# Latent attention heads: where the next head's three key chunks stand in the order of work

## The chip, the cores and the metric

The kernel runs on one core of a Trainium2 chip. The metric is the device time in microseconds of one execution on that core; the time shown for a kernel is the median of several runs. A core has five engines that work side by side, each through its own list of instructions in order, and wait for one another by semaphores: TensorE (PE in the profile: matmuls and transposes; PEld is its weight load), VectorE (DVE), ScalarE (ACT), GpSimd (POOL) and SyncE (SP), which issues most of the DMAs. Matmul results land in PSUM, eight banks of 512 columns, from which ScalarE and VectorE take them.

## The reference

The program is one inference step of a two-layer streaming encoder with a prompt of 16 + 1024 rows and a sample of 32 rows. The first layer is a forgetting attention of 8 heads. The second is a multi-head latent attention (MLA) of 8 heads, and the change concerns it alone:

```python
def mla_expand(c, w_ukv):
    kv = (c @ w_ukv).reshape(c.shape[:2] + (B_HEADS, QK_NOPE + V_HEAD))
    return kv[..., :QK_NOPE], kv[..., QK_NOPE:]

def mla_core(q_nope, q_rope, k_nope, k_rope, v, mask):
    logits = (jnp.einsum('bqhn,bkhn->bhqk', q_nope, k_nope)
              + jnp.einsum('bqhr,bkr->bhqk', q_rope, k_rope)).astype(jnp.float32) * MLA_SCALE
    if mask is not None:
        logits = jnp.where(mask, logits, NEG)
    p = jax.nn.softmax(logits, axis=-1).astype(v.dtype)
    return jnp.einsum('bhqk,bkhv->bqhv', p, v)
```

So each head has keys of its own, made from the shared latent `c` by a product with the head's part of `w_ukv`. The result is gated (SiLU of another projection), projected and added to the residual stream; a final RMSNorm follows. All is float32.

## The kernel before

Every product is made in three passes: each operand is split into a rounded part (`hi`) and a residual (`lo`), and TensorE adds hi x hi, hi x lo and lo x hi in one PSUM bank (`three_pass`, L77). The rounding is a ScalarE copy out of the bank, and the residual is a VectorE subtraction that reads the bank again. Only when the residual is done is the bank free.

The latent attention works head by head (h = 0 to 7) and in each head through eight query tiles of 128 rows (i = 0 to 7). A tile i sees i + 2 blocks of 128 keys. Its steps are:

- `scores(h, i)`: TensorE makes the logits in banks 0 to 2; VectorE adds the mask and takes the maximum (`row_max`), ScalarE takes the exponential (`exp`), VectorE scales the rows (`rescale`).
- `turn_probs(h, i)`: TensorE transposes the probabilities in groups of up to four blocks, alternately into banks 3 and 4; ScalarE rounds each group (`mla_pT_hi`) and VectorE takes its residual (`mla_pT_lo`), after which the bank is free. Tiles 5 and 6 have two groups, tile 7 has three (four, four and one block).
- `values(h, j)`: the product of transposed probabilities and values for two tiles, in bank 5. `values(h, 3)` needs all groups of tile 7.

Between these steps stand the projections, in banks 6 and 7 by turns, in the order written out by `projection_order` (L1674): value blocks for a pair of heads (in even heads), the head's gate in three chunks, and three chunks K0, K1 and K2 of the next head's keys, each 348 keys wide and six matmuls long. A key chunk is rounded into `mla_key_hi` and its residual goes to `mla_key_lo`. A chunk waits until its bank's last user has its residual done; K2 uses the bank of K0. The function `keys_due(h, i)` (L1669) says at which tile which key chunk stands. It is read by the loops of TensorE (L2434), ScalarE (L2539) and VectorE (L2695), so that the three keep one order, and by `projection_order`, from which the bank numbers come.

TensorE's order is written out by hand. At tile i it issues the scores of tile i + 1 (at tile 7 those of the next head's tile 0), then a values product if one is due, the value blocks, the first two groups of turns if i is odd, the gate chunk, the key chunks, and then all turns if i is even, or the third group if i is 7. Before the change K0 stands at tile 6, ahead of that tile's turns, and K1 and K2 stand at tile 7, between the second and the third group of its turns. The next head's first scores need K0 only, and the scores of its third tile (i = 2) need K1 and K2. The last head makes no keys. GpSimd splits the next key weights in `split_keys`, once K2 has been computed; SyncE loads them.

Of the kernel before, what the change touches and what calls it, by code (L numbers as in the profile page):

```python
# [27 lines left out]
HEADS = 8  # L28
# [1639 lines left out]

def keys_due(h, i):  # L1669

    return {6: [0], 7: [1, 2]}.get(i, []) if h + 1 < HEADS else []


def projection_order():  # L1674

    order = [("K", 0, c) for c in range(3)] + [("G", 0, c) for c in range(3)]
    for h in range(HEADS):
        for i in range(8):
            order += [("V", h // 2, b) for b in value_blocks(h, i)]
            order += [("G", h, c) for c in gate_due(h, i)]  # L1680
            order += [("K", h + 1, c) for c in keys_due(h, i)]
    return order


def latent_attention(nc, m, dram):
# [19 lines left out]
    with ExitStack() as st:  # L1705
# [532 lines left out]
        def _(pe):  # L2238
# [175 lines left out]
            for h in range(HEADS):  # L2414
                for i in range(8):
                    if h == i == 0:
                        value_block(0, value_blocks(0, 0)[2])
                        turn_probs(0, 0, TURNS_ALL)
                        continue
                    if i < 7:  # L2420
                        scores(h, i + 1)
                    elif h + 1 < HEADS:
                        scores(h + 1, 0)
                    if i == 0 and h:
                        values(h - 1, 3)
                    elif i in (2, 4, 6):
                        values(h, i // 2 - 1)
                    for t in value_blocks(h, i):
                        value_block(h // 2, t)
                    if i % 2:  # L2430
                        turn_probs(h, i, TURNS_FIRST)
                    for c in gate_due(h, i):
                        gate_chunk(h, c)
                    for c in keys_due(h, i):  # L2434
                        key_chunk(h + 1, c)
                    if i % 2 == 0:
                        turn_probs(h, i, TURNS_ALL)
                    elif i == 7:
                        turn_probs(h, i, TURNS_LAST)
# [3 lines left out]
        def _(act):  # L2443
# [83 lines left out]
            for h in range(HEADS):  # L2527
                for i in range(8):
                    if i == 6 and h + 1 < HEADS:
                        split_query(h + 1)  # L2530
                    if i % 2:
                        turn_probs(h, i, TURNS_FIRST)
                    if i < 7:
                        exp(h, i + 1)
                    elif h + 1 < HEADS:
                        exp(h + 1, 0)
                    for t in value_blocks(h, i):
                        value_block(h // 2, t)
                    for c in keys_due(h, i):  # L2539
                        key_chunk(h + 1, c)  # L2540
                    if i % 2 == 0:
                        turn_probs(h, i, TURNS_ALL)
                    elif i == 7:
                        turn_probs(h, i, TURNS_LAST)
                    for c in gate_due(h, i):
                        gate_chunk(h, c)
# [488 lines left out]
```

## Time and profile before

| | us |
|---|---|
| median of 3 runs | 1402.99 |
| lowest and highest run | 1400.26, 1404.56 |
| the profiled execution | 1408.59 |
| its span, first to last instruction | 1406.7 |
| TensorE busy in the span | 1315.9 |
| VectorE busy | 701.9 |
| POOL busy | 530.2 |
| ScalarE busy | 433.1 |
| the heads of the latent attention | about 906 to 1265 |

The profile is of one execution, and all its times are microseconds from the first instruction. Busy time of TensorE is counted to the modelled end of each matmul; successive matmuls overlap, so that the distance of two starts, not the duration in a row, is what one costs in a stream. A timeline row with "x8" merges eight instructions. Brackets at a row's end give the idle time of its engine before it and the instruction that ended it; "issue" stands where the profile shows none.

### The profile page before, as it was taken

The page shows a single profiled execution, that of the slowest core. Times are in us where ns is not written, and L with a number is a line of the kernel's source. Part 1 is how long each engine was busy: PE and PEld are TensorE (multiplying, and loading weights), DVE is VectorE, ACT ScalarE, POOL GpSimd, SP SyncE. Part 2 cuts the span into 40 slices and gives each one's busy share as a digit, 9 for nine tenths or more (in the row PEclk, how much of TensorE's full clock was granted, in tenths as well). Part 3 has the DMA queues.
Part 4 walks back from the last instruction along what each step waited for, and adds up shares of the span by engine and source line. Part 5 has one row for each costly group of instructions (what it writes and reads, how often), then busy time and mean ns, then how long its engine had stood idle before and what let it go on. Part 6 is the DMA issues. An engine that isn't in the chain of part 4 may idle for free. (4 is left out here: it accounts for less than half of the span.)

```text
span 1406.7 us, 21758 instructions
## 1 busy us (share of the span) xinstructions
PE 1315.9 (94%) x8651; PEld 1272.1 (90%) x8651; DVE 701.9 (50%) x1347; ACT 433.1 (31%) x820; POOL 530.2 (38%) x568
## 2 busy tenths in 40 slices
PE   7989999999999999989999998899999999996996
PEld 6988999999999999979999997789999999986995
DVE  5445563346344544463334587265666656553113
ACT  5312332223223322251113223243444434432101
POOL 7434252625172516154576555403122222101640
PEclk9999999999999999999999999899999999998997
DMA  5221221222122111043232167502321122006313
GB/s 203 87 82 50 72 72 53 89 72 72 50 92 71 55 64 66 25 165 131 108 106 77 50 190 261 153 13 63 74 60 39 46 63 63 12 13 213 110 51 138
DMA packets 53201, 122.21 MB, mean 87 GB/s; under 512 B 12352, under 2 KB 26816, under 8 KB 52848
## 3 DMA queue, kind: packets, MB, share of 16 engines
q1 hardware_dynamic: 50672, 112.08, 24.2%
q0 software_dynamic: 2432, 8.78, 2.3%
q8 instruction: 67, 1.10, 0.3%
q14 instruction: 30, 0.25, 0.1%
HBM read 81.69 MB, written 36.40 MB: 84 GB/s over the span
## 5 line engine op out<-in xcount | busy, mean ns | idle before, releaser
L81 PE MATMUL psum<-act,fox_slot_hi 128*128 128x358 f32 (+1 forms) x552 | 184.9, 335 | 10.1 <-DVE act L956 10.1
L82 PE MATMUL psum<-act,fox_slot_hi 128*128 128x358 f32 (+1 forms) x552 | 181.2, 328 | 0.0
L83 PE MATMUL psum<-act,fox_slot_lo 128*128 128x358 f32 (+1 forms) x552 | 181.0, 328 | 0.0
L1270 POOL TENSOR_SCALAR fox_rows<-fox_f_keys,fox_f_query 128x144 f32<-128x144 f32 (+3 forms) x64 | 50.5, 789 | 183.3 <-PE psum L687 183.1
L81 PEld LDWEIGHTS psum<-act,fox_slot_hi 128*128 128x128 f32 x552 | 105.3, 191 | 11.7 <-DVE act L956 11.6
L82 PEld LDWEIGHTS psum<-act,fox_slot_hi 128*128 128x128 f32 x552 | 105.2, 191 | 0.0
L83 PEld LDWEIGHTS psum<-act,fox_slot_lo 128*128 128x128 f32 x552 | 105.0, 190 | 0.0
L855 ACT ACTIVATE fox_pT_hi<-psum 128x512 fp32r<-128x512 f32 (+3 forms) x112 | 52.3, 504 | 103.3 <-PE psum L687 103.3
L833 ACT ACTIVATE fox_rows<-fox_rows,fox_neg_max 128x144 f32<-128x144 f32 (+3 forms) x64 | 50.6, 791 | 105.0 <-DVE fox_neg_max L1031 104.0
L81 PE MATMUL psum<-fox_slot_hi,act 128*128 128x256 f32 (+1 forms) x288 | 81.7, 284 | 0.0
L82 PE MATMUL psum<-fox_slot_lo,act 128*128 128x256 f32 (+1 forms) x288 | 81.5, 283 | 0.0
L83 PE MATMUL psum<-fox_slot_hi,act 128*128 128x256 f32 (+1 forms) x288 | 81.5, 283 | 0.0
L1567 PE MATMUL psum<-end_o_hi,end_w_hi 128*128 128x358 f32 (+1 forms) x192 | 64.3, 335 | 14.3 <-DVE end_o_lo L1633 11.5
L1063 DVE TENSOR_TENSOR fox_pT_lo<-psum,fox_pT_hi 128x512 fp32r<-128x512 f32 (+3 forms) x112 | 60.7, 571 | 22.3 <-ACT fox_pT_hi L855 21.3
L1256 POOL TENSOR_TENSOR fox_slot_lo<-fox_stage,fox_slot_hi 128x1024 fp32r<-128x1024 f32 x28 | 69.3, 2477 | 2.3
L2483 ACT ACTIVATE mla_pT_hi<-psum 128x512 fp32r<-128x512 f32 (+3 forms) x112 | 52.6, 504 | 55.1 <-PE psum L2315 54.7
L2621 DVE TENSOR_TENSOR mla_pT_lo<-psum,mla_pT_hi 128x512 fp32r<-128x512 f32 (+3 forms) x112 | 60.6, 571 | 10.8 <-ACT mla_pT_hi L2483 10.3
L81 PE MATMUL psum<-mix_o_hi,w_hi 128*128 128x358 f32 (+1 forms) x192 | 63.3, 330 | 2.1 <-POOL w_lo L1297 2.1
L81 PE MATMUL psum<-act,mla_g_hi 128*128 128x358 f32 (+1 forms) x192 | 64.3, 335 | 0.0
L1568 PE MATMUL psum<-end_o_lo,end_w_hi 128*128 128x358 f32 (+1 forms) x192 | 64.1, 334 | 0.0
L1569 PE MATMUL psum<-end_o_hi,end_w_lo 128*128 128x358 f32 (+1 forms) x192 | 63.7, 332 | 0.0
L82 PE MATMUL psum<-mix_o_lo,w_hi 128*128 128x358 f32 (+1 forms) x192 | 63.1, 329 | 0.0
(391 smaller groups left out, 3998.8 us busy)
## 6 DMA issues: line engine op xcount, KB each, us to landing
fox_x<-in_xT SPq DMA_DIRECT2D x8, 536.0 KB, 9.1
out<-fox_key SPq DMA_DIRECT2D x8, 536.0 KB, 2.7
mix_resid<-in_xT SPq DMA_DIRECT2D x8, 536.0 KB, 4.0
resid_b<-mix_resid SPq DMA_DIRECT2D x8, 536.0 KB, 2.9
q_nope<-mla_nope SPq DMA_DIRECT2D x8, 536.0 KB, 4.5
mla_query<-q_nope SPq DMA_DIRECT2D x8, 536.0 KB, 5.8
end_o_in<-gated_b SPq DMA_DIRECT2D x8, 536.0 KB, 3.6
end_resid<-resid_b SPq DMA_DIRECT2D x8, 536.0 KB, 3.6
```

Source lines behind the costliest of these rows:

```text
L81: pe.matmul(out, lh, rh, start=start and k == 0, stop=False)
L82: pe.matmul(out, lh, rl, start=False, stop=False)
L83: last = pe.matmul(out, ll, rh, start=False, stop=stop and k == n - 1)
L833: act.activation(row, row, ACT.Exp, scale=-1.0, bias=neg_max[:, n % 4:n % 4 + 1], accum_out=row_sum[:, n % 4:n % 4 + 1]).then_inc(exp_done, 1)
L855: act.activation(pT_hi[:, k:k + n, P * (i % 2):P * (i % 2) + P], PT[b][:, 0:P * n].rearrange("p (a b) -> p a b", b=P), ACT.Copy).then_inc( ...
L1063: dve.tensor_tensor(pT_lo[:, k:k + n, cols], PT[b][:, 0:P * n].rearrange("p (a b) -> p a b", b=P), pT_hi[:, k:k + n, cols].bitcast(F32), A ...
L1256: pool.tensor_tensor(lo, src, hi.bitcast(F32), ALU.subtract).then_inc(job_split, 1)
L1567: pe.matmul(out, w_hi[q][:, k, :], o_hi[:, k, col:col + w], start=k == 0, stop=False)
L1568: pe.matmul(out, w_hi[q][:, k, :], o_lo[:, k, col:col + w], start=False, stop=False)
L1569: last = pe.matmul(out, w_lo[q][:, k, :], o_hi[:, k, col:col + w], start=False, stop=k == KT - 1)
L2483: act.activation(pT_hi[:, k:k + n, P * (i % 2):P * (i % 2) + P], PT[b][:, 0:P * n].rearrange("p (a b) -> p a b", b=P), ACT.Copy).then_inc( ...
L2621: dve.tensor_tensor(pT_lo[:, k:k + n, cols], PT[b][:, 0:P * n].rearrange("p (a b) -> p a b", b=P), pT_hi[:, k:k + n, cols].bitcast(F32), A ...
```

## The change

One line of `keys_due`: K1 and K2 are listed at tile 6 with K0, and no longer at tile 7.

```diff
 def keys_due(h, i):
 
-    return {6: [0], 7: [1, 2]}.get(i, []) if h + 1 < HEADS else []
+    return {6: [0, 1, 2]}.get(i, []) if h + 1 < HEADS else []
```

Through the loops this moves both chunks on TensorE, ScalarE and VectorE, for h = 0 to 6. On TensorE they come directly behind K0 and ahead of tile 6's turns (which are issued last at an even tile); on ScalarE and VectorE their rounding and residuals come directly behind K0's, ahead of those of tile 6's turns. The order of the projections among themselves stays as it was.

## Rows read from the trace of the kernel before

**Rows 1.** Busy time over the whole span, from the page: us (share), instructions.

```profile
PE 1315.9 (94%) x8651; PEld 1272.1 (90%) x8651; DVE 701.9 (50%) x1347; ACT 433.1 (31%) x820; POOL 530.2 (38%) x568
```

**Rows 2.** Busy time by stretch, heads 5 and 6: length, then PE, PEld, DVE, ACT, POOL; granted clock, DMA.

```profile
1129.40:1171.10 41.70, 40.47 (x277) 38.75 (x276) 26.46 (x62) 16.92 (x38) 11.82 (x18) 1.00 0.21 57
1171.10:1219.40 48.30, 46.42 (x330) 45.20 (x330) 29.74 (x70) 19.89 (x46) 9.73 (x16) 1.00 0.19 49
```

**Rows 3.** Who waited for whom, TensorE, 906 to 1262 us: sum, times, longest.

```profile
PE psum L81 <- DVE mla_pT_lo L2621: 6.3, 8, 0.9
...
PE psum L81 <- issue: 1.9, 7, 0.3
```

**Rows 4.** Timeline, TensorE, boundary from head 5 to 6: start, duration, instruction.

```profile
1164.26 0.32 PE L81 MATMUL psum<-mla_c_hi,mla_kw_hi 128*128 128x348 f32 x1
...
1165.22 1.03 PE L2315 MATMUL psum<-ident,mla_probs 128*128 128x128 f32 x8
1166.53 0.36 PE L81 MATMUL psum<-mla_key_hi,mla_query_hi 128*128 128x256 f32 x1 [0.28 <-issue]
...
1167.32 1.16 PE L2315 MATMUL psum<-ident,mla_probs 128*128 128x128 f32 x8
1168.24 0.40 PE L81 MATMUL psum<-mla_c_hi,mla_kw_hi 128*128 128x348 f32 x1
...
1170.24 0.27 PE L2315 MATMUL psum<-ident,mla_probs 128*128 128x128 f32 x1
...
1170.86 0.29 PE L2302 MATMUL psum<-mla_rope_k_lo,mla_rope_q 128*128 128x272 f32 x1
1171.91 0.36 PE L81 MATMUL psum<-mla_pT_hi,mla_value_hi 128*128 128x256 f32 x1 [0.77 <-DVE mla_pT_lo L2621]
```

**Rows 5.** Timeline, ScalarE and VectorE, the same boundary.

```profile
1165.42 0.46 ACT L2453 ACTIVATE mla_key_hi<-psum 128x348 fp32r<-128x348 f32 x1 [0.89 <-PE psum L83]
...
1165.91 0.52 DVE L2558 TENSOR_TENSOR mla_key_lo<-psum,mla_key_hi 128x348 fp32r<-128x348 f32 x1
1166.48 1.29 DVE L2621 TENSOR_TENSOR mla_pT_lo<-psum,mla_pT_hi 128x512 fp32r<-128x512 f32 x2
...
1168.62 1.29 DVE L2621 TENSOR_TENSOR mla_pT_lo<-psum,mla_pT_hi 128x512 fp32r<-128x512 f32 x2 [0.62 <-ACT mla_pT_hi L2483]
...
1170.01 0.30 DVE L2609 TENSOR_SCALAR mla_probs<-mla_probs,mla_row_inv 128x144 f32<-128x144 f32 x1
1170.22 0.52 DVE L2558 TENSOR_TENSOR mla_key_lo<-psum,mla_key_hi 128x348 fp32r<-128x348 f32 x1
...
1171.38 0.28 DVE L2621 TENSOR_TENSOR mla_pT_lo<-psum,mla_pT_hi 128x128 fp32r<-128x128 f32 x1
```

**Rows 6.** Timeline, last head, which has no key chunks.

```profile
1257.76 1.29 DVE L2621 TENSOR_TENSOR mla_pT_lo<-psum,mla_pT_hi 128x512 fp32r<-128x512 f32 x2 [0.84 <-ACT mla_pT_hi L2483]
...
1258.60 0.45 PE L2315 MATMUL psum<-ident,mla_probs 128*128 128x128 f32 x1 [0.97 <-DVE mla_pT_lo L2621]
...
1259.94 0.55 PE L81 MATMUL psum<-mla_pT_hi,mla_value_hi 128*128 128x256 f32 x1 [0.89 <-DVE mla_pT_lo L2621]
```

**Rows 7.** Timeline, key chunk behind value blocks, head 4.

```profile
1121.96 0.92 DVE L2565 TENSOR_TENSOR mla_value_lo<-psum,mla_value_hi 128x256 fp32r<-128x256 f32 x2
...
1122.52 0.39 PE L81 MATMUL psum<-mla_c_hi,mla_kw_hi 128*128 128x348 f32 x1 [0.52 <-DVE mla_value_lo L2565]
```

**Rows 8.** Busy time by stretch; PEclk is the third number from the end.

```profile
739.00:743.00 4.00, 2.29 (x14) 2.33 (x15) 0.16 (x1) 2.32 (x2) 2.33 (x8) 1.00 0.33 80
743.00:750.00 7.00, 7.00 (x45) 7.00 (x44) 4.42 (x3) 3.61 (x6) 4.11 (x4) 1.00 0.75 260
931.00:1255.00 324.00, 313.13 (x2180) 301.97 (x2179) 202.11 (x471) 134.21 (x299) 65.49 (x104) 1.00 0.18 47
1254.40:1258.40 4.00, 1.93 (x16) 1.37 (x13) 3.10 (x7) 2.21 (x4) 0.00 (x0) 1.00 0.10 33
1258.50:1265.20 6.70, 5.71 (x26) 5.47 (x27) 0.84 (x2) 0.28 (x1) 0.00 (x0) 0.50 0.01 4
```

## The prediction

> **What bounds the kernel now.** I read the busy shares first: TensorE works 94% of the span, twice the share of any other engine [rows 1]. The chain that ended last follows only the last 1% of the span, so it says nothing about the latent heads. I went on to the busy time by stretch. A latent head without value blocks takes 41.70 us with 40.47 us of TensorE in it, one with them 48.30 with 46.42; VectorE has 26 to 30 us and ScalarE 17 to 20 [rows 2]. TensorE is the bound, so time is lost or won only where TensorE stands still or starts again. The view of who waited for whom lists those places: between 906 and 1262 us the longest sum, 6.3 us in 8 waits, is the probabilities-times-values product waiting for the last residual of the transposed probabilities; another 1.9 us in 7 waits falls on the next head's first scores [rows 3]. The changed chunks stand in those same seven boundaries between heads, so I read one boundary instruction by instruction [rows 4, 5].
>
> In these rows the reader should follow two points, which I call E (the end of the issue of the key chunk, where the seventh tile's turns begin: 1165.22) and S (the eighth tile's first turns: 1167.32), and V (the last values product of the head: 1171.91). Today K0 runs before E, K1 and K2 between the eighth tile's second and third group of turns. E to S is 2.10, S to V 4.59, together 6.69 us. The seven boundaries repeat this pattern, and the rows of one stand for them; the one behind head 4 has its three points at 1123.56, 1125.66 and 1130.20, so 2.10 and 4.54. It has value blocks in front, the shown one has none.
>
> **What is moved.** Twelve matmuls (K1 and K2, 128x348) on TensorE, two rounds on ScalarE (0.46 us each) and two residuals on VectorE (0.52 each), per boundary, seven times. No instruction is added or removed, no DMA is issued by the step, and the order of uses of the two projection banks stays K0, K1, K2, so no bank number changes. POOL's split of the following head's key weights waits for K2, so it may go earlier, but POOL stands then at its wait for the head's last values product; SP's key load is behind it. Both cost nothing. The new place is ahead of the turns of tile 6, since an even tile issues its key chunks before its turns; the words "behind the seventh tile's turns" don't describe what the loops do.
>
> **First part, E to S: K1 and K2 now stand in front, and K2 gets a wait.** K1 takes 0.96 us (K0: 1164.26 to 1165.22, six matmuls) [rows 4]. K2 goes to K0's bank, and that is free only when K0's residual is done: 1165.91 + 0.52 = 1166.43 [rows 5]. K1's issue ends at 1165.22 + 0.96 = 1166.18. TensorE's start after such a residual is 0.1 to 0.14 later: 1166.53 against 1166.43 in these rows, and K0 at 1122.52 after a value residual that ended at 1121.96 + 0.42 (half the merged row) [rows 7]. So K2 starts at about 1166.55, 0.37 late, and its first matmul after a stop costs 0.08 more (K1 and K2 took 1168.24 to 1170.24, 2.00 us against 2 x 0.96) [rows 4]. K2's issue ends at 1166.55 + 1.04 = 1167.59. The turns of tile 6 begin there: 2.37 us later than today. With value blocks in front (even heads) the same count holds: K0's round and residual follow its product at the same distances. This wait has no row of its own. Its bounds are 0 (K1 stood still between its neighbours with no wait) and the 0.52 us of K0 behind the value block [rows 7]; 0.37 + 0.08 is my value, worked out from the neighbouring rows.
>
> Behind K2, the distance to S does not shrink. Today S is set by ScalarE and VectorE: K0 is rounded 0.20 after E, its residual starts at E + 0.69, the first residual of the tile's turns at E + 1.26 and takes half of 1.29, and the eighth tile's turns need its bank: E + 2.10 [rows 5, 4]. After the change K2 stands in exactly K0's place ahead of these, and both engines are through with K1 (residual done near 1167.4) before K2 is full (near 1167.75). So S = 1167.59 + 2.10 = 1169.69. The stop of 0.28 before the next head's first scores [rows 4] goes, since K0's residual is old by then, but what it released was not on the path: the same bank wait at S is late next.
>
> **Second part, S to V: the cover of two waits is taken away.** Today K1 and K2 fill 2.00 us between the second and the third group of turns. The third group needs the bank of the first, whose residual starts at S + 1.30 (1168.62) and lasts about 0.65 [rows 5]. The last head has no key chunks and shows what remains: residual at 1257.76, third group at 1258.60, which is S + 2.14, after 0.97 us of idle TensorE [rows 6]. I take that. Then the third group is rounded (ScalarE has only the next head's small exponential before it, 144 columns) and VectorE must first finish the next head's rescale: 1170.01 is S + 2.69, 0.30 long, its follower began at S + 2.90 [rows 5]. The last residual, 0.28, ends at S + 3.18, and today V comes 0.25 after that end (1171.38 + 0.28 to 1171.91). V = S + 3.43, where today it is S + 4.59 with two key residuals queued ahead of the last one. The saving is 1.16 us. Bounds: third group to V is at least about 0.75 (the scores issued between, 1170.24 to near 1171.0) and at most today's 1.67; I take 1.29, close to the last head's 1.34 (1258.60 to 1259.94).
>
> **Sum.** New E to V: 2.37 + 2.10 + 3.43 = 7.90 us. Against 6.69 that is +1.21 on the three boundaries behind odd heads; against 6.64 it is +1.26 on the four behind even heads. 3 x 1.21 + 4 x 1.26 = 8.7 us. Nothing behind V takes it back, as TensorE runs nearly without a stop there. Lowest (no wait at K2, 0.75 to V): +0.22 and +0.27, 1.7 us in all. Highest (0.52 at K2, today's 1.67): about +1.75, 12.2 us. The profiled execution took 1408.59 us (span 1406.7), so the changed one should show about 1417.3; the median of the runs is 1402.99, 0.4% lower, and the same addition gives **1411.7 us**.
>
> **Rivals.**
> *1. The two stops simply go, and the kernel is faster.* Mechanism: at each boundary the stop of 0.28 disappears and the key residuals no longer delay the last residual, so the 0.77 before V goes as well [rows 4]; 7 x 1.05 = 7.4 us, 1395.6 us. For it: these are the largest regular waits of the stage [rows 3]. Against it: it needs K2's bank free when K1 ends and the third group's bank free right behind the second; the last head shows 0.97 idle there [rows 6]. It decides where the two new stops together (I count 0.37 and 0.97) stay under 1.05 us.
> *2. Stops overlap or later slack swallows them.* If the wait at K2 is near zero and V follows at the lower bound, the loss is the 1.7 us above: 1404.7 us, no change that can be told. For it: ScalarE and VectorE are half idle [rows 2]. Against: at this place they work in strict turn, one item at a time, and I know of no row with such slack.
> *3. The clock falls at the boundaries.* In the last head TensorE was busy 1.93 of 4.00 us across those stops, at granted clock 1.00, and for the following 6.70 us the clock was 0.50, the 1.2 GHz level [rows 8]. The changed boundary has in the 4 us behind S about 1.16 + 0.91 + 0.57 = 2.64 us of work (turns; third group with the scores; values from V). Another stretch with 2.29 of 4.00 kept 1.00, and so did the 7.00 behind it [rows 8]. The boundary lies between the two, nearer to the one that kept it. If it falls at each boundary, half of 6.7 us is lost each time: 7 x 3.35 = 23 us more, 1435 us; if at one or two, 1415 to 1418.
> The Trainium skill, "TensorE: Matmul & The Clock Gate", section "A second HAM failure mode: psum-queue depth-cycling", speaks for rival 3: short idle spells between groups of matmuls that cycle through PSUM banks are enough to make the clock swing. By that rule the time would be that rival's; this trace agrees for the last head, and disagrees for today's seven boundaries, which have two such spells each at clock 1.00.
>
> **How the numbers follow.** A measurement of this kernel can tell about 0.3%, 4.2 us, from no change. Forecast: 0.72. Rival 1: 0.07. Rival 2: 0.13, mostly because both of my estimates would have to be at their lower ends. Rival 3 at most boundaries: 0.08. So faster 0.07, same 0.13, slower 0.80. The forecast's own range is 1408 to 1416. The whole range reaches down toward rival 2 and up past the upper bound with one or two falls of the clock: 1405 to 1419.
>
> **What would show it.** Right: in the profile after, K2 starts some 0.2 us (idle) behind K1 with the key residual as releaser; idle of about 0.4 before the eighth tile's first turns, about 1.0 before its third group, 0.4 before the values product; the 0.28 before the next head's scores gone; seven heads each longer by 1.2 us, the last head and everything outside the latent heads the same. Wrong: the third group starting right behind the second (rival 1), a distance from E to V near 6.8 (rival 2), or a granted clock under 1.00 between 931 and 1255 us, where it is 1.00 in the boundaries read (rival 3).

## The result and the profile after

| | before | changed |
|---|---|---|
| median, us | 1403.37 | 1412.19 |
| lowest to highest | 1400.26 to 1407.66 | 1409.75 to 1413.80 |
| profiled execution (its span) | 1408.59 (1406.7) | 1413.54 (1411.8) |

The ratio of the changed kernel to the one before is 1.006, with an interval from 1.0044 to 1.0076: 8.8 us slower by the medians. The forecast was 1411.7, an addition of 8.7.

The page of the changed kernel shows TensorE with the same work in a longer span (against [rows 1]):

```profile
PE 1316.6 (93%) x8651; PEld 1271.8 (90%) x8651; DVE 701.3 (50%) x1347; ACT 434.4 (31%) x820; POOL 531.6 (38%) x568
```

Who waited for whom on TensorE, over the same heads as [rows 3] (sum in us, times, longest):

```profile
PE psum L2315 <- DVE mla_pT_lo L2621: 12.4, 16, 1.3
...
PE psum L81 <- DVE mla_pT_lo L2621: 3.5, 8, 0.9
...
PE psum L81 <- DVE mla_key_lo L2558: 0.9, 6, 0.2
```

The turns' wait for residuals is new as a large entry: 12.4 us in 16 waits, two of them in the last head as before and two at each of the seven boundaries. The values product's wait has shrunk from 6.3 to 3.5 us, the "issue" entry of 1.9 us is gone, and waits for a key residual stand in its place: 0.15 us idle before K2 at all seven boundaries, of which this view lists six.

The boundary from head 5 to 6 on TensorE, which answers to [rows 4] (start, duration, instruction, and in brackets the idle time before it with what ended it):

```profile
1166.79 0.32 PE L81 MATMUL psum<-mla_c_hi,mla_kw_hi 128*128 128x348 f32 x1
...
1169.02 0.42 PE L81 MATMUL psum<-mla_c_hi,mla_kw_hi 128*128 128x348 f32 x1 [0.15 <-DVE mla_key_lo L2558]
...
1170.09 1.04 PE L2315 MATMUL psum<-ident,mla_probs 128*128 128x128 f32 x8
...
1172.19 1.16 PE L2315 MATMUL psum<-ident,mla_probs 128*128 128x128 f32 x8 [0.47 <-DVE mla_pT_lo L2621]
1174.33 0.30 PE L2315 MATMUL psum<-ident,mla_probs 128*128 128x128 f32 x1 [0.97 <-DVE mla_pT_lo L2621]
...
1175.63 0.36 PE L81 MATMUL psum<-mla_pT_hi,mla_value_hi 128*128 128x256 f32 x1 [0.38 <-DVE mla_pT_lo L2621]
```

And on ScalarE and VectorE, which answers to [rows 5]:

```profile
1168.45 0.52 DVE L2558 TENSOR_TENSOR mla_key_lo<-psum,mla_key_hi 128x348 fp32r<-128x348 f32 x1
...
1170.29 0.46 ACT L2453 ACTIVATE mla_key_hi<-psum 128x348 fp32r<-128x348 f32 x1 [0.92 <-PE psum L83]
...
1170.78 0.52 DVE L2558 TENSOR_TENSOR mla_key_lo<-psum,mla_key_hi 128x348 fp32r<-128x348 f32 x1 [0.86 <-ACT mla_key_hi L2453]
1171.36 1.29 DVE L2621 TENSOR_TENSOR mla_pT_lo<-psum,mla_pT_hi 128x512 fp32r<-128x512 f32 x2
...
1175.09 0.28 DVE L2621 TENSOR_TENSOR mla_pT_lo<-psum,mla_pT_hi 128x128 fp32r<-128x128 f32 x1
```

The reader can walk the new boundary. K1's issue ends at about 1168.71 (1166.79 and twice 0.96), K2 starts at 1169.02 when K0's residual (1168.45 + 0.52) is done, tile 6's turns start at 1170.09. Then the chain of K2's round, K2's residual and the turns' first residual leads to tile 7's first turns at 1172.19; the third group follows after 0.97 us of idle, V after 0.38.

Not all of the loss is idle time in the rows. From K0 to V, summed over the seven boundaries, the time went from 53.85 to 62.10 us and TensorE's busy time in it from 46.53 to 48.31. So 6.5 of the 8.25 us are idle, and 1.8 are counted as busy around the stops: K2 starts 0.31 late with only 0.15 marked idle, since the last matmul before a stop has its full duration in the rows and nothing overlaps its end.

### The profile page after: what moved, and what is told of

It is laid out like the page before. It is cut to its first block and busy times, and to the rows that moved or that the text cites. A ratio compares the mean times of both kernels' runs of the same rounds, so it can differ in the third digit from the quotient of the medians.

```text
span 1411.8 us, 21758 instructions
## 1 busy us (share of the span) xinstructions
PE 1316.6 (93%) x8651; PEld 1271.8 (90%) x8651; DVE 701.3 (50%) x1347; ACT 434.4 (31%) x820; POOL 531.6 (38%) x568
## 5 line engine op out<-in xcount | busy, mean ns | idle before, releaser
L2315 PE MATMUL psum<-ident,mla_probs 128*128 128x128 f32 x352 | 52.6, 277 | 12.4 <-DVE mla_pT_lo L2621 12.4
```

Of the source, the lines that this page charges most:

```text
L2315: last = pe.transpose(PT[b][:, P * s:P * s + P], probs[n % 2][:, P * k:P * k + P], ident[:, :])
```

## The experiments

All distances below come from the traces. "K0 to V" is the time from K0's first matmul to the start of the head's last values product, averaged over the seven boundaries; the sum over the seven is compared with 53.85 us in the kernel before. The timed ratio is against the kernel before, run on the same chip; the medians given with each experiment are of that pair, so medians of different experiments are not compared.

| kernel | K0 to V, forecast | K0 to V, trace | sum against before | ratio, interval |
|---|---|---|---|---|
| before | | 7.69 | | |
| changed | 8.86 | 8.87 | +8.25 | 1.0060 (1.0044 to 1.0076) |
| e1_k1_moved | 7.90 | 7.90 | +1.46 | 1.0023 (1.0004 to 1.0042) |
| e2_behind_turns | 7.84 | 7.77 | +0.54 | 1.0023 (1.0005 to 1.0041) |
| e3_last_between | 6.91 | 6.96 | -5.16 | 0.9968 (0.9947 to 0.9989) |
| e4_spread | 6.84 | 6.80 | -6.26 | 0.9959 (0.9939 to 0.9980) |
| e6_own_bank | 8.46 | 8.44 | +5.20 | 1.0029 (1.0014 to 1.0045) |
| e7_vector_order | 6.67 | 6.68 | -7.07 | 0.9948 (0.9932 to 0.9964) |
| e8_rounds_behind | 7.14 | 7.17 | -3.68 | 0.9973 (0.9957 to 0.9989) |

(Where an expectation counts from E, 0.96 for K0 is added here; K0 behind value blocks takes 1.04.)

**Half the change.** Only K1 goes to tile 6.

```diff
-    return {6: [0], 7: [1, 2]}.get(i, []) if h + 1 < HEADS else []
+    return {6: [0, 1], 7: [2]}.get(i, []) if h + 1 < HEADS else []
```

> Half the change: K1 goes to tile 6, K2 stays between the second and third group of tile 7. Theory A (each boundary pays for a bank wait in front and for the lost cover behind): with E the start of tile 6's turns without K1, K1 adds 0.96 and meets no bank wait; tile 7's turns start 2.10 behind K1's end; K2 alone nearly covers the third group's wait (0.1 us idle instead of 0.97), but the last residual stands behind K2's, so the values product comes about 3.9 behind S. E to V = 0.96 + 2.10 + 3.88 = 6.94 against 6.69: +0.25 per boundary, +1.8 us in all, about 1405. Theory B (only the uncovered third group costs): no loss or up to 0.1 per boundary, 1403 to 1404. Theory C (only the chunks set in front cost, in proportion): half of the change's loss, +4.4 us, 1407.8.

Median 1405.59 against 1401.68. TensorE and VectorE at the boundary from head 5 to 6 (K1's issue ends at 1166.13):

```profile
1166.13 1.04 PE L2315 MATMUL psum<-ident,mla_probs 128*128 128x128 f32 x8
...
1168.24 1.16 PE L2315 MATMUL psum<-ident,mla_probs 128*128 128x128 f32 x8 [0.47 <-DVE mla_pT_lo L2621]
...
1170.37 0.30 PE L2315 MATMUL psum<-ident,mla_probs 128*128 128x128 f32 x1
...
1171.14 0.51 DVE L2558 TENSOR_TENSOR mla_key_lo<-psum,mla_key_hi 128x348 fp32r<-128x348 f32 x1
1171.57 0.28 DVE L2621 TENSOR_TENSOR mla_pT_lo<-psum,mla_pT_hi 128x128 fp32r<-128x128 f32 x1
...
1172.11 0.36 PE L81 MATMUL psum<-mla_pT_hi,mla_value_hi 128*128 128x256 f32 x1 [0.81 <-DVE mla_pT_lo L2621]
```

From the end of K1 to tile 7's turns it is 1168.24 - 1166.13 = 2.11; the third group starts 2.13 behind them with no idle marked, and the values product waits for the last residual behind K2's (1171.14, then 1171.57). So one chunk is enough to cover the third group's wait; before the change the second one was not needed there. The trace puts the loss at 0.21 per boundary, forecast 0.25. The time alone would also allow theory C's 4.4 us (its interval runs to 1.0042, 5.9 us); the trace does not, with 0.21 per boundary where C wants 0.63. Theory B's "up to 0.1" is not there either.

**Both chunks behind the seventh tile's turns,** on all three engines. The loops get a second function, `keys_late`, read behind a tile's last turns:

```diff
-    return {6: [0], 7: [1, 2]}.get(i, []) if h + 1 < HEADS else []
+    return {6: [0]}.get(i, []) if h + 1 < HEADS else []
+def keys_late(h, i):
+    return {6: [1, 2]}.get(i, []) if h + 1 < HEADS else []
...
                     elif i == 7:
                         turn_probs(h, i, TURNS_LAST)
+                    for c in keys_late(h, i):
+                        key_chunk(h + 1, c)
```

> K0 ahead of tile 6's turns as before, K1 and K2 behind them on all three engines. K2 then finds K0's residual done, the chunks cover the wait for tile 6's residuals, and nothing covers the third group of tile 7. Theory A: turns 0.86, K1 and K2 1.92, scores 0.6, S at E + 3.45 with no stop before it, then V at S + 3.43: 6.88 against 6.69, +0.19 per boundary, +1.3 us in all, 1404.7; idle of 0.97 before the third group still there, idle before K2 and before tile 7's first turns gone. Theory B (the whole loss is the uncovered third group): as slow as the changed kernel, +8.8, 1412. Theory C (only what stands in front costs): the saving behind S stays, so -1 per boundary, 1396.

Median 1404.16 against 1401.68. TensorE:

```profile
1157.82 0.32 PE L81 MATMUL psum<-mla_c_hi,mla_kw_hi 128*128 128x348 f32 x1
...
1158.78 1.03 PE L2320 MATMUL psum<-ident,mla_probs 128*128 128x128 f32 x8
...
1162.16 1.04 PE L2320 MATMUL psum<-ident,mla_probs 128*128 128x128 f32 x8
1164.26 0.30 PE L2320 MATMUL psum<-ident,mla_probs 128*128 128x128 f32 x1 [1.07 <-DVE mla_pT_lo L2630]
...
1165.57 0.36 PE L81 MATMUL psum<-mla_pT_hi,mla_value_hi 128*128 128x256 f32 x1 [0.38 <-DVE mla_pT_lo L2630]
```

Tile 6's turns to tile 7's: 3.38 us (forecast 3.45) with no idle before the latter, though K1 and K2 stand in between. The uncovered third group is there in full (1.07 idle), and the whole boundary still costs only 0.08 more than before. So the uncovered wait alone does not explain the changed kernel's 8.25 us: theory B falls. Theory C falls too, as it wanted 1396. The same two chunks, set behind tile 6's turns in place of ahead of them, save 7.7 us of the 8.25 (62.10 against 54.39 in the sums). The timed ratio's interval begins at 1.0005, 0.7 us, a little above what the boundaries show; what the rest of the median's 2.5 us is, these runs do not tell.

**K2's wait taken away.** The changed kernel, with K2 in bank 5:

```diff
-                if nth:
+                if h and c == 2:
+                    pe.wait_ge(out_ready, 4 * h - 1)
+                elif nth:
                     pe.wait_ge(proj_free[b], nth)
...
-                three_pass(pe, PJ[b][:, 0:W3],
+                three_pass(pe, (O if h and c == 2 else PJ[b])[:, 0:W3],
```

ScalarE and VectorE read the same bank for it, and `values(h, 3)` waits for its residual.

> The changed kernel, with K2 written to bank 5 (the values bank, free after tile 6's values product is taken) and not to K0's bank, so that it has no reason to wait for K0's residual. Theory A: the stop before K2 (0.15 us idle, a start 0.31 late and 0.08 slower) goes and, as the chain K2 round, residuals, tile 7's first turns hangs on K2's end, S and V come 0.39 earlier: K0's start to V 8.46 where the changed kernel has 8.85, -2.7 us against it, about 1409.5. Theory D (S is set by the queue of the three key chunks on VectorE and ScalarE, not by K2's end): S and V stay, 8.85, the stop only moves to tile 7's first turns, 1412.

Median 1408.76 against 1404.63. TensorE:

```profile
1166.58 0.32 PE L81 MATMUL psum<-mla_c_hi,mla_kw_hi 128*128 128x348 f32 x1
...
1169.46 1.04 PE L2317 MATMUL psum<-ident,mla_probs 128*128 128x128 f32 x8
...
1171.56 1.16 PE L2317 MATMUL psum<-ident,mla_probs 128*128 128x128 f32 x8 [0.47 <-DVE mla_pT_lo L2626]
...
1174.95 0.36 PE L81 MATMUL psum<-mla_pT_hi,mla_value_hi 128*128 128x256 f32 x1 [0.33 <-DVE mla_pT_lo L2626]
```

From K0's start to the start of tile 6's turns it is 2.88, three times 0.96; in the changed kernel it is 3.30 (1166.79 to 1170.09). It arrives whole at V: 8.37 at this boundary against 8.84, and 0.37 to 0.57 less at each of the seven, 0.44 on average (3.05 us in all). S stays 2.10 behind the end of K2, and so hangs on K2's end, not on the queue of three chunks (forecast 8.46, mean 8.44): theory D falls. The bank wait is then 0.44 of the 1.18 us that a boundary lost. The other 0.74 is the order alone: at this boundary S comes 4.98 behind K0's start where it came 3.06 before the change, later by the 1.92 us of the two chunks, and V follows S after 3.39 in place of 4.59, sooner by only 1.20.

**What stood ahead of the last residual.** TensorE as before; on ScalarE and VectorE K2's round and residual stand behind the last group's:

```diff
+def keys_early(h, i):
+    return [c for c in keys_due(h, i) if i == 6 or c < 2]
...
-                    for c in keys_due(h, i):
+                    for c in keys_early(h, i):
                         key_chunk(h + 1, c)
...
                     elif i == 7:
                         turn_probs(h, i, TURNS_LAST)
+                        for c in keys_due(h, i)[1:]:
+                            key_chunk(h + 1, c)
```

> The kernel before, TensorE's order untouched: only K2's round and residual stand behind the last group's on ScalarE and VectorE. Theory A (what the change gained behind S is the key work that stood in the queue ahead of the last residual): V 0.5 earlier, K0's start to V 7.14 where before has 7.66, -3.6 us, 1399.5. Rival (V waits for the next scores on TensorE anyway): at most -0.1 per boundary, 1402.5.

Median 1399.88 against 1404.63. TensorE and VectorE at the boundary:

```profile
1162.43 0.27 PE L2320 MATMUL psum<-ident,mla_probs 128*128 128x128 f32 x1
...
1163.05 0.29 DVE L2628 TENSOR_TENSOR mla_pT_lo<-psum,mla_pT_hi 128x128 fp32r<-128x128 f32 x1
1163.40 0.52 DVE L2565 TENSOR_TENSOR mla_key_lo<-psum,mla_key_hi 128x348 fp32r<-128x348 f32 x1
1163.60 0.36 PE L81 MATMUL psum<-mla_pT_hi,mla_value_hi 128*128 128x256 f32 x1 [0.27 <-DVE mla_pT_lo L2628]
```

The last residual begins 0.62 behind the third group (1163.05 - 1162.43) where it was 1.14 [rows 4, 5], and V comes 1.17 behind the group in place of 1.67. K2's residual follows at 1163.40 and nobody waits for it there. The seven boundaries gain 0.53 us each where the rival allowed 0.1, so the rival falls, and part of the gain that the change made behind S is available without moving a matmul.

**K2 behind the third group on all engines.** As the second experiment, with `keys_due` {6: [0], 7: [1]} and `keys_late` {7: [2]}.

> The kernel before, with K2 taken behind the third group of tile 7's turns on all three engines (K1 stays in front of it). Theory A: K1 covers the third group's wait (idle about 0.1), K2 and the next scores cover its round and residual, which no longer stand behind K2's; V at S + 3.85 where it was 4.59: -0.74 per boundary, -5.2 us, 1398.2. Theory B (the two chunks together are needed as cover for the third group): half a microsecond idle remains there, 0 to -0.2 per boundary, 1402 to 1403.4.

Median 1398.68 against 1401.68. TensorE:

```profile
1153.47 0.32 PE L81 MATMUL psum<-mla_c_hi,mla_kw_hi 128*128 128x348 f32 x1
...
1158.67 0.30 PE L2320 MATMUL psum<-ident,mla_probs 128*128 128x128 f32 x1
1158.73 0.40 PE L81 MATMUL psum<-mla_c_hi,mla_kw_hi 128*128 128x348 f32 x1
...
1160.40 0.36 PE L81 MATMUL psum<-mla_pT_hi,mla_value_hi 128*128 128x256 f32 x1
```

V starts 1.73 behind the third group as it did (1.67), but the group stands 0.78 earlier in the boundary (5.20 behind K0's start, where it was 5.98), and K2 runs inside the 1.73 where nothing but the next scores ran before. No idle is marked before V, nor before the third group, so the rival, that one chunk is too little cover for it, falls.

**Spread.** K0 ahead of tile 6's turns, K1 behind them, K2 ahead of the third group on TensorE but behind it on ScalarE and VectorE.

```diff
-    return {6: [0], 7: [1, 2]}.get(i, []) if h + 1 < HEADS else []
+    return {6: [0], 7: [2]}.get(i, []) if h + 1 < HEADS else []
+def keys_late(h, i):
+    return {6: [1]}.get(i, []) if h + 1 < HEADS else []
...
-                    for c in keys_due(h, i):
+                    for c in keys_due(h, i) if i == 6 else []:
                         key_chunk(h + 1, c)
...
+                    for c in keys_late(h, i) if i == 6 else keys_due(h, i):
+                        key_chunk(h + 1, c)
```

> K0 ahead of tile 6's turns, K1 behind them, K2 ahead of the third group of tile 7 on TensorE, but rounded and its residual taken behind the third group's on ScalarE and VectorE. Theory A: K1 covers most of the wait for tile 6's residuals (S at E + 2.45 with K1 in it, against 2.10 without), K2 nearly covers the third group (idle 0.15), V at S + 3.43: 5.88 against 6.69, -0.8 per boundary, -5.7 us, 1397.7. Theory B (the residuals behind tile 6 are not what sets S): S at E + 3.1, -0.15 per boundary, 1402.3.

Median 1396.53 against 1401.68. TensorE:

```profile
1154.83 0.32 PE L81 MATMUL psum<-mla_c_hi,mla_kw_hi 128*128 128x348 f32 x1
...
1158.20 1.03 PE L2320 MATMUL psum<-ident,mla_probs 128*128 128x128 f32 x8
...
1160.31 0.30 PE L2320 MATMUL psum<-ident,mla_probs 128*128 128x128 f32 x1
...
1161.62 0.36 PE L81 MATMUL psum<-mla_pT_hi,mla_value_hi 128*128 128x256 f32 x1 [0.38 <-DVE mla_pT_lo L2630]
```

Tile 7's turns come at 3.37 behind K0's start, K1 included, where they were 3.06 behind it without K1 [rows 4]: K1 costs 0.31 of its 0.96 there, as it fills a wait for residuals. In e2_behind_turns K1 and K2 stood together in that place and cost 1.28 (3.38 from tile 6's turns to tile 7's, where it was 2.10): the second chunk found nothing left to fill and cost its full length. The rival's 0.15 per boundary is far from the 0.89 that the sums show.

**Two moves on VectorE on top of that:**

```diff
                     if i < 7:
                         rescale(h, i + 1)
-                    elif h + 1 < HEADS:
-                        rescale(h + 1, 0)
-                    if i == 6:
-                        gated(h, 2)
                     for t in value_blocks(h, i):
                         value_block(h // 2, t)
+                    if i == 6:
+                        gated(h, 2)
...
                         turn_probs(h, i, TURNS_LAST)
+                        if h + 1 < HEADS:
+                            rescale(h + 1, 0)
```

> The spread kernel (K0, turns of tile 6, K1; K2 ahead of the third group, rounded behind it) with two moves on VectorE alone: the next head's first rescale goes behind the last residual, and the values product of tiles 4 and 5 is taken behind the value blocks' residuals. Theory A: V follows the last residual, 0.13 earlier per boundary (6.67 from K0's start where the spread kernel has 6.80), and K0 behind value blocks waits 0.33 in place of 0.52 us: -1.7 us against the spread kernel, 1395. Rival: the rescale was not in the last residual's way (ScalarE is), nothing changes, 1396.5.

Median 1396.12 against 1404.63, ratio 0.9948: by its ratio the fastest of these kernels, and faster than both the kernel before and the changed one (its interval overlaps the spread kernel's). TensorE and VectorE at the boundary, and TensorE's wait for value residuals, 925 to 1250 us (2.9 us in the kernel before over the same waits):

```profile
1153.65 0.32 PE L81 MATMUL psum<-mla_c_hi,mla_kw_hi 128*128 128x348 f32 x1
...
1159.13 0.30 PE L2320 MATMUL psum<-ident,mla_probs 128*128 128x128 f32 x1
...
1159.78 0.29 DVE L2630 TENSOR_TENSOR mla_pT_lo<-psum,mla_pT_hi 128x128 fp32r<-128x128 f32 x1 [0.20 <-ACT mla_pT_hi L2490]
1159.98 0.15 DVE L2615 RECIPROCAL mla_row_inv<-mla_row_sum 128x1 f32<-128x1 f32 x1
...
1160.33 0.36 PE L81 MATMUL psum<-mla_pT_hi,mla_value_hi 128*128 128x256 f32 x1 [0.27 <-DVE mla_pT_lo L2630]
```

```profile
PE psum L81 <- DVE mla_value_lo L2574: 2.0, 7, 0.3
```

The last residual starts as soon as its round is done, and the rescale (1159.98) behind it. V follows 1.20 behind the third group, 0.11 earlier than in the spread kernel, and the sum falls from 47.59 to 46.78. The difference of 1.7 us from the spread kernel that I expected is too small for these timings, as the two were not run side by side; the trace carries it.

## Why the prediction was right

Point by point, at the boundary from head 5 to 6:

| step | forecast | measured |
|---|---|---|
| K2 starts late by | 0.37 | 0.31 |
| K2 slower after the stop | 0.08 | 0.11 |
| end of K2 to tile 7's first turns | 2.10 | 2.10 |
| these to the third group | 2.14 | 2.14 |
| third group to V | 1.29 | 1.30 |
| E to V (today 6.69) | 7.90 | 7.88 |
| seven boundaries together | +8.7 | +8.25 |

- *The bound.* TensorE's busy time over the span moved by 0.7 us (1315.9 to 1316.6), and its work is the same: the loss is waiting, with the matmul ends that a stop leaves uncovered. Idle time at a boundary was forecast as 0.2, 0.4, 1.0 and 0.4; the rows say 0.15, 0.47, 0.97 and 0.38.
- *The wait at K2,* the term without a row of its own, was 0.42 in place of 0.45, two small misses of opposite sign (0.31 late, 0.11 slower). K2 started 0.05 behind the end of K0's residual, where I had taken 0.1 to 0.14 from rows whose instructions wait for other semaphores too. e6_own_bank took the wait away, and V came 0.44 earlier on average.
- *The distance to S does not shrink.* The argument was that K2 stands where K0 stood. It holds to 0.01 in the changed kernel, in e1_k1_moved (2.11) and in e6_own_bank (1171.56 - 1169.46 = 2.10).
- *The lost cover.* The last head [rows 6] was the right row to read: 2.13 to 2.14 and 0.97 idle came back at each boundary. From the third group to V that head supports less: its 1.34 was taken at granted clock 0.50 [rows 8] and without the next head's scores and rescale, so that it lies near 1.29 is partly luck. e2_behind_turns shows that the lost cover is not the loss by itself: the third group waits there too, but K1 and K2 fill the wait for the residuals of tile 6's turns, which gives most of it back.
- *The sum* was 0.45 us too high, 0.3 of it from the boundaries behind even heads, where I had kept 7.90 from E to V and the trace has 7.81 (head 4: 1133.10 less 1124.25 for K0's start and 1.04 for K0).
- *Rival 1* was right on one old stop (0.28 gone) and half right on the other (0.77 now 0.38), and fell to the new ones, together 0.15 + 0.47 + 0.97. *Rival 2* needed both estimates at their lower ends; neither was.
- *Rival 3.* The changed boundary has 2.64 us of TensorE work in the 4 us behind S, as forecast, and the clock stayed at its upper level, 2.4 GHz (third number from the end):

```profile
908.80:915.70 6.90, 4.67 (x21) 4.55 (x21) 2.28 (x6) 2.20 (x7) 1.13 (x3) 0.51 0.00 0
1133.10:1175.63 42.53, 40.55 (x277) 38.73 (x277) 26.23 (x62) 17.07 (x37) 11.78 (x18) 1.00 0.21 55
1172.19:1176.19 4.00, 2.64 (x19) 2.14 (x20) 2.89 (x10) 2.22 (x6) 0.00 (x0) 1.00 0.00 0
931.00:1258.00 327.00, 309.90 (x2144) 297.05 (x2143) 199.71 (x464) 132.14 (x292) 65.39 (x104) 1.00 0.18 47
```

The head from V to V has 42.53 us, where it had 41.71 (1130.20 to 1171.91); that is less than the boundary's 1.18 more, as the part ahead of K0 took 33.69 us (1133.10 to 1166.79) where it had taken 34.06. The same part of the five other heads differs by at most 0.04 us between the two traces, so nothing behind V takes the loss back, as forecast. Against [rows 8], the long stretch keeps 1.00 with the changed boundaries inside. The rule that the prediction took from the Trainium skill, "TensorE: Matmul & The Clock Gate", section "A second HAM failure mode: psum-queue depth-cycling", did not show at these boundaries, where the spells of 0.47 and 0.97 us did not move the clock. In the traces of all seven experiments, too, the granted clock is 1.00 from 925 to 1230 us, so the clock has no part in their differences there.

One figure of the prediction was off: the profiled execution should have taken 1417.3 and took 1413.54. The boundaries give their 8.25 us in it. The rest lies in code that is the same in both kernels: the first key chunk of head 0 starts at 863.53 where it was 865.09, and from there to K0 of the next head it takes 76.30 in place of 77.70 us. In that second stretch the kernel before ran 10.20 us at the 1.2 GHz level, the changed one 6.90 us (the first row above), which is worth about 1.65 us as an estimate, half of the difference:

```profile
910.30:920.50 10.20, 7.93 (x33) 7.30 (x33) 3.65 (x11) 3.29 (x10) 1.13 (x3) 0.50 0.00 0
```

A forecast for one profiled execution inherits such differences; the medians do not. The 1.56 us ahead of the first key chunk are not the clock's, whose mean up to there is 0.98 in both traces; their cause stays open.

## What to carry to other kernels

Where one engine does nearly all the work and waits for round trips through other engines, an independent chunk of its work is worth as much as the wait that it fills. Here one key chunk of 0.96 us cost 0.31 in such a wait. Two together in the same place cost 1.28, so only the first filled anything. All three ahead of the wait filled nothing, and with two banks the third also waited for the first. So lay the chunks one by one into the waits.

The order in the helpers' queues counts apart from the order of the matmuls: the residual that the bound engine waits for goes first, and work that nobody needs soon goes behind it. To price a cover that is about to be taken away, look for a place in the same trace that never had it, as the last pass of a loop.

## What the runs showed of the hardware

Nothing contradicts the rows of before. From the end of the releasing VectorE instruction to TensorE's next start it was 0.05 to 0.06 us at K2, at all seven boundaries, and the matmuls behind it then took about 0.1 us more (1.07 against 0.96). Before the transposes of tile 7 it was 0.14 to 0.15 us, and before the last values product about 0.25 at the boundary shown. K2 waits for one semaphore and the others for two or more; no run here changed that number alone, so it is not shown to be the reason.

Stops of 0.47 and 0.97 us, both within 2.7 us, left the clock at 1.00 at all seven boundaries.
